# RWKV pass: the order of preparation pieces and of delta, state and output parts within a step

### Which function is being tuned?

```python
def rwkv7_step(S, inp):                       # per head, S is 64 x 64
    r, w, k, v, a, b = inp
    sa = jnp.einsum('bhij,bhj->bhi', S, a)
    S = S * w[:, :, None, :] + sa[..., None] * b[:, :, None, :] + v[..., None] * k[:, :, None, :]
    y = jnp.einsum('bhij,bhj->bhi', S, r)
    return S, y

def rwkv7_mixer(p, mu, ...):
    p = p + (shift_right(p, 1) - p) * mu      # token shift of the projections
    r, k, v, wd, ad, gd = jnp.split(p, ...)
    ...                                       # decay, a, gate from low-rank products; kk normalized
    _, y = lax.scan(rwkv7_step, S0, xs)
    ...                                       # group norm, bonus, gate
```

### What was edited?

In each step every engine takes the preparation pieces first and `delta`, `state` and `norm_out` second; before it was the other way round. STEPS itself, the parts and the semaphores are as they were.

```diff
@@ rwkv_pe
         for prev, pr, k, pieces in STEPS:
+            for t, i in pieces:
+                if i == 3 and t == 0:
+                    q.wait_ge(*w_act[6])
+                    q.wait_ge(*w_dve[7])
+                prep(t, i)
             if pr is not None:
                 delta(pr, k)
             if prev is not None:
                 state(prev, k)
             for args in norm_steps(prev, k):
                 norm_out(*args)
-            for t, i in pieces:
-                if i == 3 and t == 0:
-                    q.wait_ge(*w_act[6])
-                    q.wait_ge(*w_dve[7])
-                prep(t, i)
```

### Where does the old version spend its time?

How to read it: one execution, slowest core, us unless ns; L and a number is a source line. 1 busy time by engine, 2 the same in 40 slices (tenths; PEclk the granted TensorE clock), 3 DMA queues, 4 the chain that set the end, 5 groups by cost and what they waited for, 6 DMA issues and landing times.

```text
span 3166.5 us, 87741 instructions; the slowest of 8 cores (3149.3 to 3166.5 us)
## 1 busy us (share of the span) xinstructions
PE 2215.6 (70%) x36740; PEld 1348.1 (43%) x36740; DVE 1710.1 (54%) x2899; ACT 1728.7 (55%) x3341; POOL 632.8 (20%) x1100
## 2 busy tenths in 40 slices
PE   2567777777777777766666665368884677787787
PEld 1354555544555556554444443123332333333333
DVE  2566555666556665566666666223332654636374
ACT  3677666777767677565666663265542433414131
POOL 0322211222212222221111220122225700000000
PEclk9788878779887687777777776579996888888899
DMA  5010001000010000000000000601106911010101
GB/s 141 28 29 17 15 29 29 29 29 3 29 29 29 29 3 23 15 15 15 15 16 13 5 2 13 180 14 54 47 34 127 159 46 57 14 60 14 51 10 40
DMA packets 57025, 119.46 MB, mean 38 GB/s; under 512 B 7008, under 2 KB 30560, under 8 KB 56640
## 3 DMA queue, kind: packets, MB, share of 16 engines
q1 hardware_dynamic: 26112, 93.96, 9.1%
q0 software_dynamic: 30528, 19.90, 4.9%
HBM read 116.42 MB, written 17.30 MB: 42 GB/s over the span
## 4 chain that ended last, share of the span: by engine, by line
PE 44%; ACT 21%; DVE 21%; issue 9%; DMA 3%; DVEq 0%; SPq 0%; ACTq 0%; POOL 0%; POOLq 0%
PE pb L499 10%; PE pcq L532 6%; PE pcq L1582 4%; PE pcq L1574 3%; PE pcq L1222 2%; PE pb L1231 2%; ACT utok L716 2%; DVE TT L937 2%; PE pb L1182 2%; PE pb L1574 2%; DVE NL L926 2%; DVE cB L1665 1%; DVE hd L1665 1%; PE pbf L550 1%; DVE At L910 1%
## 5 line engine op out<-in xcount | busy, mean ns | idle before, releaser
L499 PE MATMUL pb<-uT,w_in_bf 128*128 128x256 bf16 (+2 forms) x1872 | 354.3, 349 | 45.4 <-ACT lwbuf L727 31.7
L499 PEld LDWEIGHTS pb<-uT,w_in_bf 128*128 128x128 bf16 x1872 | 187.2, 107 | 194.2 <-issue 95.9
L736 ACT ACTIVATE tmp<-pb,pc 128x256 f32<-128x256 f32 (+2 forms) x234 | 131.9, 567 | 248.0 <-PE pb L499 246.5
L937 DVE TENSOR_TENSOR TT<-pcq,TT 128x512 bf16<-128x512 f32 x325 | 209.8, 683 | 99.4 <-PE pcq L532 98.5
L532 PE MATMUL pcq<-NL 64*64 64x64 bf16 x9360 | 224.3, 207 | 41.9 <-DVE S L965 21.3
L532 PEld LDWEIGHTS pcq<-NL 64*64 64x64 bf16 x9360 | 200.2, 122 | 104.9 <-issue 99.6
L1574 PE MATMUL pcq<-u2T,wu 128*128 128x512 bf16 x928 | 232.3, 394 | 0.0
L1032 POOL COPY carry<-tmp 128x1 f32<-128x1 f32 x234 | 43.4, 186 | 842.5 <-ACT tmp L736 842.0
L532 PE MATMUL pcq<-TT,NL 64*64 64x64 bf16 x5200 | 151.9, 207 | 85.0 <-ACT NL L789 45.1
L789 ACT ACTIVATE NL<-pcq 128x512 bf16<-128x512 f32 x325 | 190.2, 597 | 9.0 <-PE pcq L532 8.1
L532 PEld LDWEIGHTS pcq<-TT,NL 64*64 64x64 bf16 x5200 | 128.1, 121 | 120.3 <-issue 108.1
(11 more groups left out here) (248 smaller groups left out, 5361.4 us busy)
## 6 DMA issues: line engine op xcount, KB each, us to landing
xb<-xl SPq DMA_DIRECT2D x65, 512.0 KB, 4.2
hb<-hmid SPq DMA_DIRECT2D x33, 512.0 KB, 3.3
wu<-w_up POOLq DMA_DIRECT2D x176, 64.0 KB, 8.2
xbc<-xl SPq DMA_DIRECT2D x18, 512.0 KB, 7.4
hmid<-xrc SPq DMA_DIRECT2D x17, 512.0 KB, 2.9
out<-hb SPq DMA_DIRECT2D x16, 512.0 KB, 2.6
w_dn_bf<-w_down POOLq DMA_DIRECT2D x22, 256.0 KB, 20.3
kbuf<-w_in SPq DMA_DIRECT2D x4, 896.0 KB, 6.4
```

The source lines that it names most:

```text
L499: ins = e.matmul(b[:, 0:W], w_in[:, dk, cc * 128:(cc + 1) * 128], uT[:, dk, 0:W], start=(dk == 0), stop=(dk == 7))
L736: ins = e.activation(out=tmp[z % 2][:, 1:W + 1], in_=ringP["pj", t, cc][:, 0:W], func=AF.Copy, scale=pc[:, MU + cc:MU + cc + 1])
L937: ins = e.tensor_tensor(out=TT[x][n][:, :, :], in0=two(ringC["T", ch, lev]), in1=TT[x][o][:, :, :], op=ALU.add)
```

### What were the times without the change?

| | |
|---|---|
| time, median of 3 runs | 3169.31 us (3166.23 to 3211.84) |
| the profiled execution's own time | 3168.08 us |
| its span, slowest core | 3166.5 us (cores 3149.3 to 3166.5) |
| granted TensorE clock, mean of that core | 0.812 |
| TensorE busy over the span | 2215.6 us (70%) |
| ScalarE, VectorE, GpSimd busy | 1728.7 us (55%), 1710.1 us (54%), 632.8 us (20%) |
| stretch 600 to 800 us: TensorE, ScalarE, VectorE, GpSimd busy | 145.66, 141.39, 118.81, 47.97 us of 200 |
| stretch 1600 to 1700 us: the same | 69.68, 61.06, 59.79, 17.27 us of 100 |

### What happened to the run time?

Slower: a run takes 0.96% more time than it did.

| | before | after |
|---|---|---|
| time, median | 3170.37 us (4 runs) | 3199.57 us (4 runs) |
| ratio after to before | | 1.0096, 95% interval 1.0076 to 1.0116 |
| RWKV pass, from the first M to the last, core 7 | 1779.2 us | 1816.2 us |
| a second pair of a four-chunk tile, median of 11 | 38.4 us | 44.8 us |
| a first pair of a four-chunk tile, median of 11, the last of which prepares a single chunk | 59.2 us | 56.1 us |

The account below looks back on a forecast made before the run. The prediction took handovers between engines, none full, to bound the recurrence pass. First pairs gain 1 to 2 us, second pairs lose 2 to 3 us, net 12 us over twelve wide tiles: 3169 + 12 = 3181 us, between 3135 and 3230.

Parts of the forecast that it names:

- What bounds the pass: Recurrence pass: TensorE, ScalarE and VectorE each busy 60 to 75%, none full; handovers between them bound it.
- The first pair wins: Pieces 0 to 9: first of two 4.1 us normalizations falls where ScalarE is idle; 1 to 2 us less per tile.
- no projection lies between the last two steps any more: First pair, steps 9 and 10: no projection between them, counted within the 1 to 2 us gain per tile.
- The second pair loses: Pieces 10 to 19: VectorE's and ScalarE's groups land ahead of awaited work, partly hidden; 2 to 3 us more per tile.
- the first product group now stands ahead of the second mask: Second pair, VectorE: first group of four products, priced 2.9 us, moves from step 3 to ahead of the second mask.
- The last product group ahead of the last addition: Second pair, VectorE: last group lands ahead of the last addition; part of the 2 to 3 us loss per tile.
- ScalarE's exponentials ahead of the copies: Second pair: ScalarE's groups, 1.86 us, come ahead of three levels' copies instead of two; part of the 2 to 3 us.
- The narrow tiles: Eight narrow tiles: the same two effects at half width, taken as zero.
- The sum: Net about 1 us more in each of twelve wide tiles, 12 us: 3169 + 12 = 3181 us.
- The forecast's way to the other side: Normalizations vanish, second pair's groups stay hidden: 5 us less per wide tile, 2 us per narrow; about 3093 us.

### Why was the prediction right, and where its sum was too small?

The main cause of the 29 us is one piece on one engine. With the preparation first, VectorE does the four products of piece 12 (t, At, t, Bt) ahead of the mask of the second chunk's products, for which TensorE waits; before, it did them behind that mask, where TensorE did not wait for them. TensorE's wait for that mask rose from 1.2 to 6.2 us in the second pair that was looked at. With that piece alone put back behind the recurrence, on VectorE alone, the kernel took 3156.47 us, a ratio to before of 0.9982 (interval 0.9957 to 1.0007) where the whole change gave 1.0096: the whole loss is gone.

- **What bounds the pass.** The forecast said handovers, with no engine full. It holds: a second pair has 28.96 us of work on TensorE before and 28.78 us after, and takes 38.1 and 45.8 us.
- **The first pair wins.** Foreseen at 1 to 2 us for each tile, because the first normalization moves into ScalarE's idle step; measured 3.1 us (59.2 to 56.1). With the normalizations alone moved it was 2.1 us, at no cost in the second pair (37.6 us), and the kernel took 3151.47 us, a ratio to before of 0.9931. The forecast also counted it a gain that no projection lies between the last two steps any more. That isn't shown: with all of pieces 0 to 9 first and the second half left as it was, first pairs took 54.7 us but second pairs 39.9 us, together 94.6 us against 94.7 us with the normalizations alone, and the ratio was 0.9922, the same within the intervals. In the pair looked at, TensorE's wait for one mask fell from 4.7 to 1.2 us and that for the other rose from 3.3 to 4.8 us; a load of an input chunk into one of two buffers stands ahead of that one now, and what it costs was not tried.
- **The second pair loses.** Foreseen at 2 to 3 us; measured 6.4 us (38.4 to 44.8). This is the term that was mis-sized. The mechanism, named in the forecast, is the right one: the first product group now stands ahead of the second mask. But its price was read from the group of piece 16, 2.9 us, and taken as partly hidden. The group that moved there is that of piece 12, which runs beside three operations of GpSimd. The trace of before had its own price, 5.2 us (665.84 to 671.05 us); ahead of the mask it takes 5.4 us, and almost nothing of it is hidden: TensorE's wait grew by 5.0 us. With GpSimd's part moved behind the mask, and VectorE's program left alone, the group took 3.2 us and the kernel 3177.87 us.
- **The other groups.** The last product group ahead of the last addition and the groups between cost another 1.2 us for each pair: with all four behind the recurrence the second pair went from 40.6 to 39.4 us and the kernel to a ratio of 0.992 to before (interval 0.9892 to 0.9948).
- **ScalarE's exponentials ahead of the copies.** The forecast counted these as a loss too. TensorE's wait for the copies did grow, from 2.3 to 5.0 us in that pair, but this order can't be taken back by itself: with the exponentials of pieces 13, 15 and 17 put back behind the recurrence the kernel got slower still, 3224.16 us, because VectorE's products then waited for them with the additions behind. With VectorE's groups out of the way, 1.0 us was left against the pair of before.
- **The narrow tiles.** Taken as zero; measured 630.6 and 631.6 us for all eight two-chunk tiles.
- **The sum.** Net 1 us in each of twelve tiles, 12 us, was forecast: 24 to 36 us lost in the second pairs, 12 to 24 us won in the first. Measured on core 7: eleven second pairs 71.9 us longer, the twelfth, which prepares the single chunk, 4.0 us; eleven first pairs 37.8 us shorter, the pair of the single chunk 2.1 us; the narrow tiles 1.0 us longer. That is 37.0 us, and the first M came 7.7 us earlier, so that 29.3 us are left (29.2 us by the kernel's medians). Both terms came out larger than forecast, the loss by more, and the net was forecast at under half. That the sign held with so small a net is in part luck: a net of 1 us between two ranges of 1 us each could as well have been nothing. The forecast's way to the other side, some 5 us won in each wide tile, is reachable only in part and not by this change: three orders came to about 3 us for a tile (ratios 0.9920 to 0.9931): the normalizations alone first, the first half's pieces first, and everything first but for VectorE's product groups.

What is left open: why the second pair is 1.5 us longer than before when only pieces 0 to 9 are moved, though its own pieces stand where they stood. With the normalizations alone moved the first pair is longer by as much and the second is not, so the border between the pairs may have moved and nothing else; no run settles it.

### What carries over to other kernels?

When every engine works through one list in program order, shifting independent work by one step changes no sum; ask for each piece what latency-bound operation it now stands ahead of, on each engine by itself, and choose piece by piece: here three normalization pieces first and all others second gave 0.9931 of the time, one order for the first half of the list and the other for the second 0.9922, while one order for all gave 1.0096. Price the piece that moves from its own rows, not from a sister instance elsewhere: the same four instructions took 3.0 us in one step and 5.2 to 5.4 us in another. And don't delay a producer's piece on one engine while its consumer's on the next stays early: that made the kernel slower (1.0176), where delaying the consumer's alone made it faster than the whole change (0.9982 and 0.992).

### What did the runs show of the hardware?

VectorE's operations on 128x512 float32 with both inputs in SBUF took 0.68 to 0.75 us alone. In the group of piece 12 after the change, beside GpSimd operations on SBUF, they took 0.94 to 1.65 us; with GpSimd's operations moved away they were back at 0.69 to 0.75 us, the first of the group excepted (0.94 us, the last 0.4 us of GpSimd's TT lay beside it). A few first products kept 0.68 us with a GpSimd operation beside them, so the overlap alone doesn't give the length. GpSimd's own product on kf took 1.27 us at its shortest and 1.59 to 2.14 us in other instances. VectorE's mask of AkT, with one input in PSUM and one in SBUF, took 0.67 to 0.68 us in all 65 instances after the change, each with GpSimd's TT beside more than half of it; with piece 12 second on VectorE, eleven of them had GpSimd's product on kf beside all of them and took 0.68 us too. None ran without GpSimd. The Trainium skill, "SBUF — State Buffer", section "Who interferes with whom", says that a VectorE instruction with two SBUF inputs contends with a GpSimd instruction that reads SBUF, and one with at most one SBUF input does not; the trace agrees on the first count (0.94 to 1.65 against 0.68 to 0.75 us, with the few exceptions named), and on the second as far as it goes: 0.68 us whether GpSimd lay beside part or all of the mask, and no instance alone.

The granted clock was 0.75 in the second pair before and 0.72 after, 0.82 and 0.84 in the first pair. TensorE's own busy time in the pairs stayed within 0.4 us, and over the whole kernel on core 7 it was 2215.6 us before and 2216.9 us after, so the clock has hardly any part in the 29 us.
